# Reordering the end of a layer's token mixing: an evacuation, a square root and the first half tiles of the output projection

## The diff under test

On ScalarE the copy of the second delta-rule output moves from the end of unit 2 to behind the exponentials of unit 3, and the square root of the delta rule's means from behind the units to unit 5, ahead of the copies of the transposes. On VectorE its reciprocal goes ahead of the product with the gate. On TensorE the delta-rule spread moves ahead of the last values, and the first four of the eight steps of the way back's tiles 0 and 1 are done before and behind the attention's spread, once the delta-rule half of `y_mix` is there. The banks of the way back are turned by three so that tile 0 has one that is free.

```diff
             if n == 4:
                 o_sums()
                 at_sums(0)
+            if n == 5:
+                o_spread()
             values(n)
             if n == 0:
                 project(22)
-        o_spread()
         at_sums(1)
+        by_dve("gdn", "y")
+        back_tile_pe(pe, STREAM["mixout", l], l, 0, y_mix, range(KT // 2))
         at_spread()
+        back_tile_pe(pe, STREAM["mixout", l], l, 1, y_mix, range(KT // 2))
...
+            if n == 3:
+                outputs(1)
+            if n == 5:
+                by_dve("gdn", "o_ms")
+                act.activation(o_root, o_root, ACT.Sqrt).then_inc(S("gdn_by_act"), 1)
...
             if n == 2:
                 fresh_values(1)
-                outputs(1)
-        by_dve("gdn", "o_ms")
-        act.activation(o_root, o_root, ACT.Sqrt).then_inc(S("gdn_by_act"), 1)
         weighted(1)
...
+        by_act("gdn", "o_root")
+        dve.reciprocal(o_rn, o_root).then_inc(S("gdn_by_dve"), 1)
         by_act("gdn", "z")
         own_dve(dve.scalar_tensor_tensor(pz[:, 0:4], y_mix[:, 0:4], param("gdn_norm_g", l, 1), pz[:, 0:4], ALU.mult, ALU.mult))
-        by_act("gdn", "o_root")
-        dve.reciprocal(o_rn, o_root).then_inc(S("gdn_by_dve"), 1)
...
+    def back_bank(call, j):
+
+        return (j + 3 if call < DEPTH else j) % 4
+
+    def back_tile_pe(pe, first, call, j, source, parts):
+        if parts[0] == 0:
+            wait_chunk(pe, first + j)
+        for k in parts:
+            mm = pe.matmul(bank(back_bank(call, j), T), chunk(first + j)[:, k], source[:, k], start=(k == 0), stop=(k == KT - 1))
+        return mm
+
+    def back_pe(pe, first, call, source, after=None, begun=0):
         for j in range(KT):
             if j >= 4 and j % 2 == 0:
                 pe.wait_ge(S("back_added"), 4 * call + j // 2 - 1)
             elif j >= 4:
                 pe.wait_ge(S("x_ready"), 4 * BACK_NORMS[call] + (j - 3) // 2)
-            wait_chunk(pe, first + j)
-            for k in range(KT):
-                mm = pe.matmul(bank(j % 4, T), chunk(first + j)[:, k], source[:, k], start=(k == 0), stop=(k == KT - 1))
-            mm.then_inc(S("chunk_used"), 1)
+            back_tile_pe(pe, first, call, j, source, range(KT // 2 if j < begun else 0, KT)).then_inc(S("chunk_used"), 1)
...
                 layer_pe(pe, l)
                 pe.wait_ge(S("nsa_by_dve"), count("nsa_by_dve", "y", l))
-                pe.wait_ge(S("gdn_by_dve"), count("gdn_by_dve", "y", l))
-                back_pe(pe, STREAM["mixout", l], l, y_mix)
+                back_pe(pe, STREAM["mixout", l], l, y_mix, begun=2)
```

More of the change, by code:

```diff
@@ L2057, in build @@
     BACK_NORMS = (1, 4, 7)
-    def back_pe(pe, first, call, source, after=None):
+    def back_bank(call, j):
[7 more added lines that the diff above has]
+    def back_pe(pe, first, call, source, after=None, begun=0):
         for j in range(KT):
@@ L2075, in back_dve @@
             if gate_col is None:
-                ins = dve.tensor_tensor(xt[:, j], bank(j % 4, T), xt[:, j], ALU.add)
+                ins = dve.tensor_tensor(xt[:, j], bank(back_bank(call, j), T), xt[:, j], ALU.add)
             else:
-                ins = dve.scalar_tensor_tensor(xt[:, j], bank(j % 4, T), gate_col[:, j:j + 1], xt[:, j], ALU.mult, ALU.add)
+                ins = dve.scalar_tensor_tensor(xt[:, j], bank(back_bank(call, j), T), gate_col[:, j:j + 1], xt[:, j], ALU.mult, ALU.add)
             ins.then_inc(S("back_added"), 1) if j % 2 == 0 else ins.then_inc(S("x_ready"), 1)
```

## The program it belongs to

```python
def token_mix(h, w_in, ...):
    (qkv, z, b_raw, a_raw, q_n, kc, vc, ks, vs, kw, vw, g_raw) = split_cols(h @ w_in, IN_SIZES)
    y_gdn = gated_deltanet(...)           # 4 heads x 128, delta rule in chunks
    y_nsa = native_sparse_attention(...)  # 8 heads x 64
    return jnp.concatenate([y_gdn, y_nsa.astype(y_gdn.dtype)], axis=-1) @ w_out

# end of gated_deltanet
    o = rms_norm(o, norm_g) * jax.nn.silu(z.reshape(hd).astype(jnp.float32))
# end of native_sparse_attention
    o = rms_norm(o, out_norm_g)
# around it
        x = x + mod[:, 1, 2][:, None, :] * y.astype(x.dtype)
```

## Where the time went without the edit

| | |
|---|---|
| time, median of 3 runs | 2025.48 us (2022.67 to 2028.22) |
| profiled execution, its own time | 2019.11 us |
| its span | 2017.3 us |
| TensorE (PE) busy | 1912.9 us, 95% |
| VectorE (DVE) busy | 884.7 us, 44% |
| ScalarE (ACT) busy | 414.9 us, 21% |
| GpSimd (POOL) busy | 827.3 us, 41% |
| the chain that ended last | PE 84%, DMA 5%, DVE 4%, issue 3% |

### Its profile

How to read it: one execution, slowest core, us unless ns; L and a number is a source line. 1 busy time by engine, 2 the same in 40 slices (tenths; PEclk the granted TensorE clock), 3 DMA queues, 4 the chain that set the end, 5 groups by cost and what they waited for, 6 DMA issues and landing times.

```text
span 2017.3 us, 45982 instructions
## 1 busy us (share of the span) xinstructions
PE 1912.9 (95%) x19510; PEld 1662.2 (82%) x19510; DVE 884.7 (44%) x2014; ACT 414.9 (21%) x1043; POOL 827.3 (41%) x858
## 2 busy tenths in 40 slices
PE   6999999989999999999998999999999898889898
PEld 3999988878999999998887999997877777644455
DVE  3577644544553377614454333224465544311112
ACT  1211032341110111103243111011353210110011
POOL 2888731006888688873100688920032200001110
PEclk9999999999999999999999999999999899999999
DMA  9799833415775499943341344543321111999995
GB/s 391 258 316 350 317 113 105 153 38 179 253 255 199 145 327 332 336 153 115 106 158 41 127 168 168 180 145 115 105 74 55 34 45 58 375 412 399 350 393 203
DMA packets 111360, 405.81 MB, mean 201 GB/s; under 512 B 13888, under 2 KB 14144, under 8 KB 110400
## 3 DMA queue, kind: packets, MB, share of 16 engines
q1 hardware_dynamic: 87408, 325.61, 44.8%
q10 hardware_dynamic: 19152, 71.05, 10.1%
q0 software_dynamic: 4608, 6.31, 0.9%
HBM read 445.91 MB, written 1.05 MB: 222 GB/s over the span
## 4 chain that ended last, share of the span: by engine, by line
PE 84%; DMA 5%; DVE 4%; issue 3%; POOL 2%; ACT 1%; SPq 0%; DVEq 0%; POOLq 0%; ACTq 0%
PE ps L867 27%; PE ps L912 14%; PE ps L1368 7%; PE ps L2067 4%; PE ps L3394 3%; PE ps L2141 3%; PE ps L3420 2%; PE ps L2540 2%; PE ps L3378 2%; DMA ring<-in_experts_down 2%; PE ps L3431 1%; DMA ring<-in_weights 1%; PE ps L1365 1%; PE ps L2192 1%; DMA arena<-in_experts_down,cst 1%
## 5 line engine op out<-in xcount | busy, mean ns | idle before, releaser
L867 PE MATMUL ps<-sq,arena 128*128 128x128 f32 x2112 | 251.8, 276 | 0.0
L831 POOL TENSOR_TENSOR arena<-ring 128x512 f32<-128x512 f32 (+1 forms) x176 | 175.6, 998 | 171.8 <-PE ps L867 107.9
L867 PEld LDWEIGHTS ps<-sq,arena 128*128 128x128 f32 x2112 | 244.5, 193 | 0.0
L867 PE MATMUL ps<-h,ring 128*128 128x128 f32 x1408 | 178.4, 279 | 5.6 <-ACT h L653 3.1
L836 POOL TENSOR_TENSOR arena<-ring,arena 128x512 f32<-128x512 f32 (+1 forms) x176 | 176.9, 1005 | 13.8
L834 POOL TENSOR_TENSOR arena<-arena,ring 128x512 f32<-128x512 f32 (+1 forms) x176 | 178.4, 1014 | 0.0
L832 POOL TENSOR_TENSOR arena<-ring 128x512 f32<-128x512 f32 (+1 forms) x176 | 177.2, 1007 | 0.0
L867 PEld LDWEIGHTS ps<-h,ring 128*128 128x128 f32 x1408 | 167.9, 194 | 8.9 <-ACT h L653 4.7
L912 PE MATMUL ps<-arena 128*128 128x128 f32 x1408 | 173.6, 275 | 0.0
L1368 PE MATMUL ps<-h,ring 128*128 128x256 f32 x768 | 172.2, 381 | 0.0
L912 PEld LDWEIGHTS ps<-arena 128*128 128x128 f32 x1408 | 165.3, 192 | 0.0
(11 more groups left out here) (585 smaller groups left out, 3162.2 us busy)
## 6 DMA issues: line engine op xcount, KB each, us to landing
ring<-in_weights SPq DMA_DIRECT2D x427, 512.0 KB, 4.0
arena<-in_weights ACTq DMA_DIRECT2D x86, 512.0 KB, 5.2
arena<-in_experts_up SPq DMA_DIRECT2D x16, 2048.0 KB, 18.3
ring<-in_experts_up SPq DMA_DIRECT2D x16, 2048.0 KB, 19.6
cst<-in_weights ACTq DMA_DIRECT2D x42, 512.0 KB, 5.1
arena<-in_experts_down SPq DMA_DIRECT2D x8, 2048.0 KB, 16.9
ring<-in_experts_down SPq DMA_DIRECT2D x8, 2048.0 KB, 22.3
cst<-in_consts ACTq DMA_DIRECT2D x1, 1860.0 KB, 9.8
```

The costliest lines, as they stand in the source:

```text
L831: pool.tensor_tensor(to[:, 0], a21, a22, ALU.add).then_inc(S("sum_one"), 1)
L867: mm = pe.matmul(into, weight[:, k], moving[:, k], start=(k == 0), stop=(k == half - 1))
```

## Forecast, written ahead of the run

TensorE was taken to bound the end of each layer's mixing, where every gap in it moves the end. The gains 5.0 + 2.5 + 4.5 = 12.0 us gave a predicted 2013.5 us, range 2008 to 2020.

## Measured

The kernel now needs 0.69% less time.

The changed kernel takes 2014.1 us in the median of 19 runs (2002.09 to 2025.93), the kernel before 2028.67 us in 19 runs beside it (2015.17 to 2038.34). The ratio is 0.9931 with a 95% interval of 0.9909 to 0.9953, so the change makes the kernel faster by 14 us, between 9.5 and 18.5.

What follows compares the result with a forecast made beforehand.

Steps and rivals of the forecast that it cites:

- The copy: ScalarE, unit 3: with the second delta-rule output's copy behind the exponentials, nearly all of TensorE's 2.51 us wait goes; 5.0 us in both layers.
- The clock: TensorE behind that wait: up to 3.1 and 1.4 us lost to low clock; 2.5 us counted together, with half confidence.
- The tail: End of each mixing: second sums gain about 0.2 us, half tiles and spread run without a gap; 4.5 us for both layers.
- The table load: ScalarE, within the tail term: the 1.28 us table load moves into a ScalarE wait; no separate gain given.
- That it passes on: Feed-forward behind each mixing: bound by TensorE, so the 12.0 us sum passes on.
- The danger named: New gap of about 1.3 us ahead of the second sums drops the clock in both layers: about 2032 us; slower 0.02.

## Afterwards

### Why the prediction was right

The forecast was 2013.5 us from a median before of 2025.48; measured were 2014.1 us, with the kernel before at 2028.67. That the two agree within 0.6 us is partly luck: the median of three runs that the forecast started from lay 3.2 us below the later one of 19, and the gain was larger than the 12.0 us forecast, by 2.6 us between the medians. What held are the mechanisms of the three terms of the gain.

The main cause of the gain: TensorE, which bounds the kernel at the end of each mixing, stands idle there for less time, and two thirds of it come from one exchange in ScalarE's order. The traces measure it as a stretch in each layer, from the scores of unit 3 to the first feed-forward matmul behind the mixing; the two stretches together became 14.28 us shorter, 9.5 us of it by the exchange. With the copy of the second delta-rule output put behind the exponentials alone, the kernel took 2013.61 us against 2026.57 (ratio 0.9937, interval 0.9915 to 0.9959), and the stretches 9.5 us shorter. With only the changes at the end of the mixing (root, spread, half tiles), here called the tail, it took 2020.91 us (0.9974, interval 0.9954 to 0.9993).

**The copy (forecast 5.0 us, measured 5.2).** ScalarE works through its list in order. It waited 2.41 us for an output that nobody needed soon, and behind that stood the exponentials that everything needed. TensorE's next scores waited 2.51 us for them. With the two exchanged, the scores for unit 4 start 5.98 us behind those for unit 3 instead of 8.56: 2.58 us a layer, the whole wait, because the arguments of the exponentials had been ready and ScalarE does them under the output matmuls.

**The clock (forecast 2.5 us, bound 4.5; measured 4.4).** The forecast took it that TensorE runs slower behind the wait and would not without it, and counted half of what that could be worth. Behind the wait the kernel before showed a granted clock of 0.54 over 7.4 us in the first layer and 0.78 over 7.0 us in the second; the changed one showed 1.00. This was the only term that was off by more than 0.3 us. Ten matmuls with unused results, put into the wait of the old kernel, which left the start of the next scores where it was, brought the clock back to 1.00 and made the stretches 2.81 and 1.58 us shorter. In the first layer, then, the idle engine costs twice: once for the wait and once for the slow matmuls behind it. The Trainium skill, "TensorE: Matmul & The Clock Gate", section "What's actually happening", says that activity is what releases the throttle, between the levels of 1.2 and 2.4 GHz; the filled wait agrees with that. But the fall isn't certain: with the tail alone, the same 2.51 us wait was followed by 0.54 in one layer and 1.00 in the other, and that other layer was 1.58 us shorter for it. In all six traces the clock fell behind the wait in three of four cases (both layers before, one of two with the tail alone), and at this place in none of the eight where the wait was gone or filled. Half confidence was too low; the full 4.5 us would have been slightly too high. The 4.4 us are those of an execution in which the clock fell in both layers; over many runs the mean granted clock rose from 0.9765 to 0.9793, worth about 4 us by estimate from how time and clock go together in the runs of the kernel before.

**The tail (forecast 4.5 us, measured 4.7).** 2.35 us in a layer without the exchange, 2.38 and 2.37 us with it. The first part of it was seen rightly as nearly worthless: moving the root and the spread forward saves 0.2 us, since the spread of 1.95 us now stands ahead of the last values, and the squares, and with them the attention's sums, wait for those. Two waits of 0.74 us went, and one of 1.36 us appeared that wasn't there before. The worth comes from the half tiles: with the way back in one piece the waits of 0.65 us ahead of the attention's spread and 1.39 us behind it are back, and each layer is 2.18 us longer. The half tile of 1.8 us ahead of the spread is longer than the wait that it fills and delays the spread by over a microsecond, but since its matmuls had to be done anyway, what counts is that TensorE has no idle time from there on.

**The table load** of 1.28 us went where ScalarE waited: in the first layer it runs from 423.47 to 424.75 us, and the copies of the transposes behind it still wait 0.50 us for TensorE. The Trainium skill, "ScalarE: Activation LUTs", section "What ACT_TABLE_LOAD costs", gives 1283 ns for the load and some 1380 ns for a drain with it. The trace agrees with the first, and shows no second: the square root starts at 424.76, directly behind the load, and the load starts at 423.47, directly behind the last work of the exponentials, which ends at 423.45.

**That it passes on.** The forecast let the gain pass through the feed-forward behind each layer, as bound by TensorE. It did: in the profiled executions the second block began 13.7 us earlier (1327.4 instead of 1341.1 us). The difference to 14.28 is in unchanged code: the changed execution took 1.7 us more between the two stretches, where one pause of TensorE lasted 2.2 us instead of 0.6, and 1.0 us less behind them. With the copy alone that pause was 0.6 us again.

**Sum.** Forecast 12.0 us; in the traces 5.2 + 4.4 + 4.7 = 14.3 us, and 7.76 + 6.52 = 14.28 between the fixed points. The medians differ by 14.6 us. That these agree so closely is in part chance, since whether the clock falls differs from one execution to the next: for the copy alone the traces give 9.5 us and the medians 13.0.

**The danger named**, that the new wait ahead of the second sums would make the clock fall over the tail, didn't come: the wait is 1.36 us, and the clock was 1.00 from 425 to 441 us and from 1070 to 1090 us, over the tail of both layers.

One thing would have misled: a single execution of each kernel. The two profiled ones took 2019.11 and 2019.02 us. They differ in the RWKV part, which is the same code: 180.9 us against 193.5, at a granted clock of 0.95 against 0.80 over 75 us of it. The gain had to be read where the change acts, and the total from many runs. The 12.6 us that the profiled run lost there are no consequence of the change that the medians show: these are 14.6 us apart, as much as the changed stretches give.

### What to carry to other kernels

In an engine's list, whatever can wait belongs behind what another engine is waiting for; look for a copy that waits for a late result while the operands of the next critical operation are ready. Where a bounding TensorE has a short wait ahead of a long product, begin the product with the operands that are there, even if the piece is longer than the wait. Measure such a change between two fixed points around it, because a clock that comes and goes elsewhere moves one execution's total by as much as the change does.

### What the runs showed of the hardware

A wait of 2.51 us of TensorE, which ended at 416.58 us, was followed by a granted clock of 0.54 from 417.6 to 425 us, and useless matmuls in the wait made that layer's stretch 2.81 us shorter. In another program of this study the same wait was followed by 0.54 in one layer and 1.00 in the other.

The spread of the times of one kernel goes mostly with this clock. In the 26 runs of the kernel before that stand beside the experiments, time and mean granted clock have a correlation of -0.91; the run with the highest clock (0.983) took 2014.55 us, the one with the lowest (0.971) 2031.66 us, and the slowest 2033.97 us at 0.974.
